# Delta rule on eight cores: D2 before the key product, the spread of the key norm between D4 and U

**Profiler page.** How to read it: one execution, slowest core, us unless ns; L and a number is a source line. 1 busy time by engine, 2 the same in 40 slices (tenths; PEclk the granted TensorE clock), 3 DMA queues, 4 the chain that set the end, 5 groups by cost and what they waited for, 6 DMA issues and landing times. The chain is left out here.

```text
span 1214.4 us, 33742 instructions; the slowest of 8 cores (1189.9 to 1214.4 us)
## 1 busy us (share of the span) xinstructions
PE 1082.9 (89%) x14354; PEld 1039.5 (86%) x14354; DVE 775.2 (64%) x1544; ACT 548.4 (45%) x1121; POOL 361.9 (30%) x524
## 2 busy tenths in 40 slices
PE   6899799999998376988899998999987999999996
PEld 6899799999987266888888888888886999999996
DVE  5667756845548825766776767764655588776453
ACT  5242332225533145555655566555433444444352
POOL 0003598700965103232332223332241033331000
PEclk9999899999989687999999999999999899888998
DMA  7725553545432610121201000111002545455531
GB/s 200 222 70 124 136 160 95 119 134 152 118 95 70 152 47 2 42 72 43 69 23 38 27 22 23 33 33 33 18 4 71 199 145 185 166 162 176 182 118 36
DMA packets 124966, 115.84 MB, mean 95 GB/s; under 512 B 30464, under 2 KB 111488, under 8 KB 124800
## 3 DMA queue, kind: packets, MB, share of 16 engines
q1 hardware_dynamic: 124816, 113.68, 32.7%
HBM read 95.77 MB, written 16.71 MB: 93 GB/s over the span
## 5 line engine op out<-in xcount | busy, mean ns | idle before, releaser
L1015 PE MATMUL in_pp<-in_x_hi,in_w_hi 128*128 128x416 f32 (+1 forms) x352 | 133.8, 380 | 29.9 <-DVE in_w_lo L815 29.8
L1017 PE MATMUL in_pp<-in_x_hi,in_w_lo 128*128 128x416 f32 (+1 forms) x352 | 127.8, 363 | 0.0
L1016 PE MATMUL in_pp<-in_x_lo,in_w_hi 128*128 128x416 f32 (+1 forms) x352 | 127.6, 363 | 0.0
L2201 PE MATMUL rw_ring<-rw_XD,rw_Dpt 64*64 64x128 f32 (+1 forms) x1584 | 93.8, 256 | 20.9 <-DVE rw_XD L1922 18.3
L2062 ACT COPY rw_XD<-rw_ring 128x256 f32<-128x256 f32 x132 | 48.8, 369 | 123.5 <-PE rw_ring L2201 119.8
L2201 PEld LDWEIGHTS rw_ring<-rw_XD,rw_Dpt 64*64 64x64 f32 x1584 | 75.3, 133 | 29.6 <-DVE rw_XD L1922 16.3
L1015 PEld LDWEIGHTS in_pp<-in_x_hi,in_w_hi 128*128 128x128 f32 x352 | 70.4, 200 | 34.6 <-DVE in_w_lo L815 21.5
L742 ACT ACTIVATE home_zo<-in_zrow,in_rest 128x416 f32<-128x416 f32 (+1 forms) x50 | 31.8, 636 | 140.5 <-issue 78.6
L1894 DVE STREAM_TRANSPOSE rw_Dpt<-rw_XD 128x256 f32<-128x256 f32 x99 | 43.8, 443 | 77.0 <-ACT rw_XD L2062 77.0
L815 DVE TENSOR_TENSOR in_w_lo<-home_raw,in_w_hi 128x1024 fp32r<-128x1024 f32 x38 | 56.9, 1496 | 47.2 <-ACT in_w_hi L709 46.8
L1376 PE MATMUL tail_bank<-tail_xn_hi,tail_w_hi 128*128 128x264 f32 (+1 forms) x272 | 81.3, 299 | 0.0
(11 more groups left out here) (442 smaller groups left out, 3224.5 us busy)
## 6 DMA issues: line engine op xcount, KB each, us to landing
home_raw<-in_w_in SPq DMA_DIRECT2D x38, 512.0 KB, 5.2
early_raw<-in_w_gate SPq DMA_DIRECT2D x15, 512.0 KB, 3.2
early_raw<-in_w_val SPq DMA_DIRECT2D x15, 512.0 KB, 3.2
scratch_zr<-home_zo SPq DMA_DIRECT2D x36, 208.0 KB, 2.6
home_raw<-in_w_down SPq DMA_DIRECT2D x8, 512.0 KB, 3.4
early_raw<-in_w_down SPq DMA_DIRECT2D x8, 512.0 KB, 3.5
home_raw<-scratch_zr SPq DMA_DIRECT2D x7, 576.0 KB, 5.3
home_raw<-in_w_gate SPq DMA_DIRECT2D x7, 512.0 KB, 3.3
```

Of the source, the lines that this page charges most:

```text
L1015: pe.matmul(out, wh[:, k, :], of_slot(xh, x, k), start=(k == 0), stop=False)
L1016: pe.matmul(out, wh[:, k, :], of_slot(xl, x, k), start=False, stop=False)
L1017: mm = pe.matmul(out, wl[:, k, :], of_slot(xh, x, k), start=False, stop=(k == KD - 1))
L2201: last = pe.matmul(out[h, j, :], l[h, j], by, start=alone or (opens and n == 0 and j == 0), stop=alone or (closes and n == len(terms) - 1 ...
```

**Timings so far.**

| | before |
|---|---|
| median of 3 runs | 1215.38 us (1214.0 to 1260.74) |
| profiled execution | 1216.21 us, span of its slowest core 1214.4 us |
| PE busy / DVE / ACT / POOL, whole span | 89% / 64% / 45% / 30% |
| 600 to 700 us (delta rule) | PE 90.64, DVE 68.72, ACT 57.99, POOL 29.88 us; granted clock 1.00 |
| 700 to 800 us (delta rule) | PE 90.30, DVE 70.03, ACT 57.13, POOL 30.85 us; granted clock 1.00 |

**Task.**

```python
kk = (k * k_k).reshape(hs)
kk = kk / jnp.maximum(jnp.sqrt(jnp.sum(kk * kk, axis=-1, keepdims=True)), L2_EPS)
k = k * (1.0 + (a - 1.0) * k_a)
def step(S, inp):
    r_t, w_t, k_t, v_t, kk_t, a_t = inp
    sa = jnp.einsum('bhvk,bhk->bhv', S, -kk_t)
    S = (S * w_t[:, :, None, :] + sa[..., None] * (kk_t * a_t)[:, :, None, :]
         + v_t[..., None] * k_t[:, :, None, :])
    return S, jnp.einsum('bhvk,bhk->bhv', S, r_t)
```

**Change tried.** Three lists of steps change, and no operation is added or dropped. TensorE sends D2 ahead of AakT in both halves. VectorE takes Dt2 (the transpose that D4 needs) ahead of the masks of AakT and AqbT, in both halves. In the odd half, TensorE's `kinv` goes from between Z64 and X64t to between D4 and U, and VectorE's `inv` and `kkn` go behind Dt2 and behind X2.

```diff
-PE_HALF = [("AabT Z32 RH+ X32 AakT D2 RH AqbT Z64 Vt X64t D4 U w D8 S X4 Y+ Y AqkT centred ss squares").split(),
-           ("AabT Z32 RH+ X32 AakT D2 RH AqbT Z64 kinv X64t D4 U Vt D8 S X4 spread Y+ Y bonus AqkT g").split()]
-DVE_HALF = ["Dt D O X32 Xt32 AakT AqbT Dt2 X64t Dt4 X2 hat_b Dt8 X3 L Sadd X4 Xt S AqkT sg".split(),
-            "Dt D O X32 Xt32 inv AakT AqbT Dt2 kkn X64t Dt4 X2 b Dt8 X3 hat_b y_inv Sadd X4 Xt S y_scale y_bonus y_gate bonus AqkT".split()]
+PE_HALF = [("AabT Z32 RH+ X32 D2 AakT RH AqbT Z64 Vt X64t D4 U w D8 S X4 Y+ Y AqkT centred ss squares").split(),
+           ("AabT Z32 RH+ X32 D2 AakT RH AqbT Z64 X64t D4 kinv U Vt D8 S X4 spread Y+ Y bonus AqkT g").split()]
+DVE_HALF = ["Dt D O X32 Xt32 Dt2 AakT AqbT X64t Dt4 X2 hat_b Dt8 X3 L Sadd X4 Xt S AqkT sg".split(),
+            "Dt D O X32 Xt32 Dt2 inv AakT AqbT X64t Dt4 X2 kkn b Dt8 X3 hat_b y_inv Sadd X4 Xt S y_scale y_bonus y_gate bonus AqkT".split()]
```

**Outcome.** Change in run time: +0.4%.

| | before | after |
|---|---|---|
| median | 1212.66 us (33 runs) | 1218.38 us (33 runs) |
| ratio, 95% interval | | 1.004 (1.0028 to 1.0053) |
| profiled execution | 1216.21 us | 1216.8 us |
| span of core 4, its clock | 1214.4 us, 0.943 | 1214.9 us, 0.945 |
| span of core 7, its clock | 1193.0 us, 0.960 | 1206.5 us, 0.948 |

The change makes the kernel 0.4% slower, 4.9 us by the ratio. The spans of core 4, the slowest in both profiled executions, hardly differ, because its delta rule happened to begin 5.3 us later in the one before. The delta rule itself does differ: from the first to the last of the 33 masks O (VectorE's masking of the product AabT, once a half turn) it takes 434.12 us before and 438.42 us after (starts 467.68 to 901.80, and 462.35 to 900.77).

What follows compares the result with a forecast made beforehand. TensorE, working its list in order, is held only where a product's copy is not back; 0.18 us gained and 0.44 us lost make +0.26 us an odd half, +4.2 us over sixteen: 1219 us, range 1214 to 1223 us.

Steps and rivals of the forecast that it cites:

- both of its terms: Odd half: X64t follows Z64 at 1.22 us instead of 1.40, gaining 0.18 us; D8 starts 0.44 us later after D4.
- the strongest rival: Odd halves: Z64's copy back so early that X64t doesn't wait; gain 7 us, about 1208 us; no chance of its own.

**Why the time was forecast rightly, and half of its cause was not.**

The measured outcome is a slowdown of 0.4%, 4.9 us by the ratio (1218.38 us beside 1212.66 us). It has two main causes, and the larger one was not forecast.

**The larger cause: D2 ahead of the key product in the very first half turn, 2.4 us.** The first turn takes 26.04 us instead of 23.51, mean of eight cores; about 0.2 us of that belongs to the smaller cause. In that half turn TensorE has no steps of an earlier chunk to do. Before, the key product's 16 matmuls (1.71 us at half clock) covered the two VectorE steps that make D2's operand. With D2 sent first TensorE stands still for 0.99 us (core 7, 461.43 to 462.42), while its granted clock is still 0.50, which is 1.2 GHz. Two things follow:
- The key product starts 3.88 us after the half turn's first product instead of 1.73. ScalarE takes its list in order: the copy of the key product's other half waits 1.85 us until VectorE has masked the key product, and a table load, a tanh and the copy of D4 stand behind it. D4's copy comes 8.25 us after the first product instead of 6.46 (means of eight cores).
- The clock reaches 1.00 6.6 to 7.8 us after the first product instead of 3.1 to 4.5. On four of the eight cores it falls to 0.50 again for 3.4 us around the start of the next half turn. Those have first turns of 26.39 to 26.75 us, the other four 25.47 to 25.49 us.

Two runs show that this one swap is the cause. The old kernel with only this half turn's order changed had a first turn of 26.12 us, and the changed kernel with only this half turn's order put back had one of 23.65 us. A third splits it: the changed kernel with the stop filled by 16 useless matmuls had its clock up as early as the kernel before, no second fall, and a first turn of 24.80 us. That is more work in less time, but still 1.3 us over the kernel before, with D4's copy at 7.57 us. An estimate from these rows: from the key product's start to its mask it takes 1.96 us with the change and about 1.1 us in the filled run, so some 0.85 us of D4's delay of 1.79 us is the low clock and some 0.9 us the order alone. The second fall adds 0.56 us in the mean. No run changed ScalarE's list, so its part is read from rows and not tested.

The forecast said of this part: D2 comes forward by 0.5 us, D4 has no hold of its own, "so I count nothing for it". That was the step that failed. It was read from the steady turns, where D2's copy did come forward (by 0.87 us, core 7) and nothing else moved: with the whole change and with the norm's steps alone they take the same 25.28 us. Yet with D2's order moved alone they took 25.19 us instead of 25.10, and in the last four turns, which take 0.35 us more in sum with the whole change and nothing more with the norm's steps alone, it costs as well. The large miss is at the start of the loop, where a list of steps runs without the half that belongs to the chunk before. The forecast has no row from that stretch.

On how long such a start runs at the low clock, the Trainium skill, "TensorE: Matmul & The Clock Gate", section "What's actually happening", says that the number of matmuls at the low clock at a kernel's start differs from run to run of the same kernel. The traces agree in kind: eight cores of one execution, with one program, came up 3.1 to 4.5 us after their first product before the change. They show this between cores and at a start within the kernel, not between runs.

**The smaller cause: the spread of the key norm moved behind D4, 1.9 us by the run with it alone** (ratio 1.0016, 0.9998 to 1.0033, which holds 1.000; its trace shows it, with 0.18 us in each of eleven steady turns, 2.0 us in sum). The forecast said 0.26 us in each of sixteen, 4.2 us. The mechanism was right, in both of its terms:
- X64t follows Z64 by the length of its copy: forecast 1.22 us, measured 1.21 us (1.40 before), with TensorE idle for 0.55 us.
- D8 follows D4 by the work put between them: forecast 2.74 us, measured 2.68 us (2.30 before), as the spread took 0.87 us there and not 0.92.
- X64t to D4 grew by 0.02 us and D8 to X4 shrank by 0.03 us (2.35 to 2.32). The sum is -0.19 + 0.38 + 0.02 - 0.03 = 0.18 us, so `kkn` and b (VectorE's preparation steps) behind X2 show no cost, as forecast.
- What was mis-sized most is the count. The last four turns were taken to pay the same; with the spread moved alone they took 27.17, 30.51, 37.00 and 35.19 us (27.52, 30.36, 36.78, 35.19 before), which is about nothing in sum. They hold more steps (the outputs y); which of these takes up the delay was not traced.

The reasons differ from the sum, then: a term twice too large hid one that was missing. The time of 1219 us was near the measured 1218.38 us by that accident, and by a second one: the forecast added 4.2 us to the 1215.38 us of three runs, where 33 runs gave a median of 1212.66 us.

**The side forecast as the strongest rival** was that X64t wouldn't wait and the time would be 1208 us. Earlier work on D2 didn't shorten the copy of Z64: it starts when Z64's last matmul ends, and X64t waited 0.55 us. Its sum also used the wrong term: without that wait, Z64 to X64t would shrink by the spread's 0.92 us and D4 to D8 grow by 0.44 us, which is 0.48 us an odd half and 7.7 us in all, not 7 us. The time is about 1208 us by either.

**A second theory of mine fell.** With another product (the transpose of v, Vt) put into the wait before X64t, I expected steady turns of 24.90 us; they took 25.17. The idle time went, but the chains from D4 to D8 and from D8 to X4 came out at 2.42 and 2.43 us, 0.1 us over what was expected. The 0.1 us lies between VectorE's addition and the product that needs it (0.53 us from start to start, 0.44 us in the kernel before). What holds it there stays open.

**What to carry to other kernels.**

A list of steps that is tuned on the steady turns has to be read for its first turn too: a product that looks free to move may be the only work there. Here a stop of 1 us at TensorE's low clock, and a product that came 2.1 us later, made the first turn 2.4 us longer. Follow what waits for the product that is moved back too: here it was a copy in ScalarE's list, with the copy of D4 behind it. Before moving a block out of a wait, write down what else stands in that wait and how long its chain is: here 0.87 us of cover taken from one chain opened 0.55 us of idle time, and it went into another wait that had only 0.48 us to fill. Split a small change (0.4%) by the spacing of a repeated step over all cores; steady turns agreed to 0.02 us, while whole runs leave an interval of 0.3%.

**What the runs showed of the hardware.**

- A stop of 0.99 us within the first 3 us of work at the low clock delayed the rise to 1.00 from 3.1 to 4.5 us after the first product to 6.5 to 7.9 us, on all 24 cores of three kernels that have the stop.
- Useless work can pay at a cold start: 16 extra matmuls of 128 columns, 1.71 us at the low clock, made the first turn 1.2 us shorter than leaving TensorE idle for 0.99 us (one run, eight cores).
- After a start with a stop in it the clock can fall again: on core 7 it was at 1.00 by 467 us, then 0.60 and 0.55 in the windows 473 to 477 us. TensorE had been busy for 3.4 us of the 6 us from 467 to 473, with no idle time over 1.3 us. In the kernel before it was busy for 3.7 us of the 6 us from 463 to 469, and the clock stayed at 1.00 from 463 us on. It fell on 14 of the 24 cores with the stop and on none of the 40 without it.
- A block of 16 matmuls of 128 columns took 1.71 us at a granted clock of 0.50 and 0.87 us at 1.00, a factor of 1.97.
